# Gate projections in the norm stretches, a four-wide Exp and one conv tap on ScalarE, in an eight-core decoder-layer kernel

**Profiler page.** The page is one execution under the profiler, slowest core; times in us unless marked ns, Lnnn a source line. Parts: engine busy times, 40 slices in busy tenths (PEclk is TensorE's granted clock), DMA queues, the critical chain, the costliest instruction groups (busy, mean ns, idle before and its releaser), DMA issues.

```text
span 2912.4 us, 57205 instructions; the slowest of 8 cores (2873.7 to 2912.4 us)
## 1 busy us (share of the span) xinstructions
PE 2099.9 (72%) x19157; PEld 1745.0 (60%) x19157; DVE 1710.1 (59%) x3570; ACT 1307.6 (45%) x3007; POOL 153.2 (5%) x281
## 2 busy tenths in 40 slices
PE   3755565676576969776877777876877697778777
PEld 2544444555465758655766657655766586657666
DVE  1534554755447765776567657666667656765632
ACT  1334564344423644365444553455436443654331
POOL 1100000000000000010001000100001000100000
PEclk8886675788887989788988898888988898889899
DMA  9996999397974726694467536772668266835544
GB/s 185 202 221 140 199 200 209 111 225 172 145 220 151 258 68 207 193 283 134 160 202 246 201 102 207 229 250 77 225 212 280 67 210 207 273 103 180 175 145 173
DMA packets 147402, 541.92 MB, mean 186 GB/s; under 512 B 18944, under 2 KB 21200, under 8 KB 146240
## 3 DMA queue, kind: packets, MB, share of 16 engines
q1 hardware_dynamic: 117648, 412.06, 43.1%
q0 software_dynamic: 29472, 126.19, 21.7%
HBM read 541.78 MB, written 75.83 MB: 212 GB/s over the span
## 4 chain that ended last, share of the span: by engine, by line
PE 43%; DVE 20%; DMA 16%; issue 10%; ACT 8%; DVEq 1%; SPq 0%; POOL 0%; ACTq 0%; POOLq 0%
PE PS L426 21%; DMA wslot<-scr 6%; PE PS L435 5%; PE PS L2055 4%; DMA wslot<-w_in 2%; DVE tmpA_p L1314 2%; DMA XF_p<-sgdn 2%; DMA scr<-wslot 2%; DMA WB_p<-cmv 2%; PE PS L1573 2%; DVE hnT_p L410 1%; PE PS L833 1%; PE PS L1574 1%; ACT xn_p L386 1%; DMA mkp<-OG_p 1%
## 5 line engine op out<-in xcount | busy, mean ns | idle before, releaser
L426 PE MATMUL PS<-hnT_p,wslot 128*128 128x256 bf16 x7424 | 959.3, 293 | 157.8 <-DMA wslot<-scr 55.3
L426 PEld LDWEIGHTS PS<-hnT_p,wslot 128*128 128x128 bf16 x7424 | 764.7, 105 | 309.1 <-issue 178.0
L1314 DVE SCALAR_TENSOR_TENSOR tmpA_p<-CIN_p,CF,tmpA_p 128x256 f32<-128x256 f32 x576 | 279.0, 484 | 62.1 <-DVE tmpA_p L1314 2.3
L2164 DVE TENSOR_TENSOR FA_p<-tmpA_p,PS 128x256 bf16<-128x256 f32 x176 | 73.1, 419 | 190.6 <-PE PS L426 119.9
L2055 PE MATMUL PS<-wslot,FA_p 128*128 128x256 bf16 x1408 | 163.5, 273 | 11.8 <-DVE FA_p L2164 7.0
L1573 PE MATMUL PS<-WA_p,WB_p 128*128 128x128 bf16 (+1 forms) x512 | 108.0, 267 | 74.0 <-ACT WA_p L1677 34.9
L2055 PEld LDWEIGHTS PS<-wslot,FA_p 128*128 128x128 bf16 x1408 | 135.8, 98 | 30.5 <-issue 15.1
L435 PE MATMUL PS<-wslot,FA_p 128*128 128x256 bf16 x1024 | 126.4, 275 | 17.9 <-DVE FA_p L1928 11.1
L418 PE MATMUL PS<-CB,xn_p 128*128 128x128 bf16 x400 | 40.1, 279 | 133.3 <-DVE xn_p L401 133.1
L2109 ACT ACTIVATE tmpA_p<-PS 128x256 f32<-128x256 f32 x176 | 66.8, 384 | 147.5 <-PE PS L426 146.9
L1311 DVE TENSOR_SCALAR tmpA_p<-CIN_p,CF 128x256 f32<-128x256 f32 x192 | 67.1, 350 | 106.1 <-ACT CIN_p L1251 105.9
(11 more groups left out here) (433 smaller groups left out, 4421.8 us busy)
## 6 DMA issues: line engine op xcount, KB each, us to landing
wslot<-scr SPq DMA_DIRECT2D x652, 512.0 KB, 4.9
wslot<-w_in POOLq DMA_DIRECT2D x36, 512.0 KB, 16.3
scr<-wslot SPq DMA_DIRECT2D x36, 512.0 KB, 11.2
XF_p<-cmk POOLq DMA_DIRECT2D x16, 1024.0 KB, 8.0
wslot<-scr SPq DMA_DIRECT2D x32, 384.0 KB, 5.4
ORX_p<-xp POOLq DMA_DIRECT2D x8, 1024.0 KB, 6.8
XF_p<-xp POOLq DMA_DIRECT2D x8, 1024.0 KB, 6.3
yp<-XF_p POOLq DMA_DIRECT2D x8, 1024.0 KB, 8.9
```

The source lines that it names most:

```text
L426: ins = E.e.matmul(pb(b, ntok), lhsT=wv(t, k, ncols, j * 128, 128), rhs=src[:, k * ntok:(k + 1) * ntok], start=(k == 0), stop=(k == nk - 1))
L1314: E.e.scalar_tensor_tensor(out=CACC[r][:], in0=CIN[cc % 8][:, i:i + TB], scalar=cw[:, i * 24 + cc:i * 24 + cc + 1], in1=CACC[r][:], op0=AL ...
L2164: E.e.tensor_tensor(out=P.FA[:, c * P.tb:(c + 1) * P.tb], in0=P.tmpA[c % 4][:], in1=pb(K.bank(key), P.tb), op=ALU.mult).then_inc(*K.to("ff ...
```

**Old kernel.**

| what | value |
| --- | --- |
| time, 3 runs | 2916.68 us median (2908.54 to 2917.49) |
| the profiled execution | 2913.93 us, span of the slowest core 2912.4 us |
| TensorE busy | 2099.9 us (72%) |
| VectorE busy | 1710.1 us (59%) |
| ScalarE busy | 1307.6 us (45%) |
| chain that ended last | PE 43%, DVE 20%, DMA 16%, issue 10%, ACT 8% |
| first conv tap, L1311 on DVE | x192, 67.1 us, 350 ns each |
| copy of a qkv chunk, L1251 on ACT | x192, 70.7 us, 372 ns each |
| HBM read, written | 541.78 MB, 75.83 MB: 212 GB/s over the span |

**Computes.**

```python
proj = (h @ w_in).astype(f32)                       # h = rmsnorm(x)
rq, rk, rv, rg, qkv, z, bb, aa, ga, gb = jnp.split(proj, _offsets(IN_SIZES), axis=-1)
...
y_a = (jax.nn.silu(rg) * o_r) @ w_branch_a          # o_r: retention, group-normed
full = jnp.concatenate([buf, qkv], axis=1)          # causal conv, CONV_W = 4
out = full[:, 0:t] * w[0]
for i in range(1, CONV_W):
    out = out + full[:, i:i + t] * w[i]
qkv = jax.nn.silu(out)
...
y_b = (rmsnorm(o_g) * jax.nn.silu(z)) @ w_branch_b  # o_g: gated delta rule
merged = jax.nn.sigmoid(ga) * y_a + jax.nn.sigmoid(gb) * y_b
x = x + merged @ w_out
# cross-attention of rmsnorm(x): 4 heads, 256 memory tokens; for a sample, its own cached keys and values
s = jnp.einsum('bthd,bmhd->bhtm', q, mk) * (X_HD ** -0.5)
p = jax.nn.softmax(s, axis=-1)
x = x + jnp.einsum('bhtm,bmhd->bthd', p, mv).reshape(b, t, D_MODEL) @ w_xo
x = x + (jax.nn.silu(h2 @ w_gate) * (h2 @ w_up)) @ w_down   # h2 = rmsnorm(x)
```

**Patch.**

- For blocks 1 to 7, the 8 tiles of ga and gb leave the projection. The 4 ga tiles are worked in the norm after the output projection of the block before, the 4 gb tiles in the norm after its cross-attention, in 4 turns each in place of 2. The weight plan follows. The last block's post part keeps 2 turns. In the diff, where only the ga norm and its ScalarE or TensorE side are shown, the gb norm is changed alike.
- What stays of the projection of these blocks is 12 qkv tiles and 8 gate tiles (rg, z), spread evenly. Block 0 stays as it was.
- The samples' cross-attention is cut in two. Blocks 3 to 6 take the keys of 4 sequences each, and their scores gather in one 128x32 tile; one Exp for the four stands in the mixers' first setup of that block. The values (casts and matmuls) of these four follow in the next block's projection, so in blocks 4 to 7. Key products and reductions are put behind single conv chunks.
- The first conv tap goes from VectorE to ScalarE, as a Copy with a scale out of PSUM, ahead of the copy that it did already. The tap's column (`cw[:, 72 + cc]`) is that of the last of the four taps; VectorE does the other three.

```diff
@@ -81,9 +81,24 @@
         W_IN_TILES.append((_k, _c0 + _o, min(WC, _n - _o), _o))
 KIND_TILES = {k: [t for t in W_IN_TILES if t[0] == k] for k in ("rq", "rk", "rv", "ba", "qkv")}
 GATE_TILES = [t for t in W_IN_TILES if t[0] in ("rg", "z", "ga", "gb")]
-PROJ_TILES = KIND_TILES["rq"] + KIND_TILES["rk"] + KIND_TILES["rv"] + KIND_TILES["ba"]
+FIRST_TILES = KIND_TILES["rq"] + KIND_TILES["rk"] + KIND_TILES["rv"] + KIND_TILES["ba"]
 for _i, _t in enumerate(GATE_TILES):
-    PROJ_TILES += KIND_TILES["qkv"][_i:_i + 1] + [_t]
+    FIRST_TILES += KIND_TILES["qkv"][_i:_i + 1] + [_t]
+EARLY_GATES = [t for t in GATE_TILES if t[0] in ("rg", "z")]
+LATE_GATES = {k: [t for t in GATE_TILES if t[0] == k] for k in ("ga", "gb")}
+LATER_TILES = KIND_TILES["rq"] + KIND_TILES["rk"] + KIND_TILES["rv"] + KIND_TILES["ba"]
+_g = 0
+for _i, _t in enumerate(KIND_TILES["qkv"]):
+    _n = (_i + 1) * len(EARLY_GATES) // len(KIND_TILES["qkv"])
+    LATER_TILES += [_t] + EARLY_GATES[_g:_n]
+    _g = _n
+PROJ_END = ("z", EARLY_GATES[-1][3])
+
+
+def proj_tiles(blk):
+    return LATER_TILES if blk else FIRST_TILES
+
+
 SMALL_AT = 1
 KN_AT = 19
 GN_TURN = 4
@@ -213,19 +228,23 @@
 def weight_plan():
 
     full = lambda W: [(W, 0, 8, h * WC, WC) for h in range(NQ)]
-    proj = [("w_in", 0, 8, c0, n) for _, c0, n, _ in PROJ_TILES]
+    w_in = lambda tiles: [("w_in", 0, 8, c0, n) for _, c0, n, _ in tiles]
+    proj = w_in(proj_tiles(0))
     branch = []
     for h in range(0, NQ, BR_TILES):
         branch += full("w_a")[h:h + BR_TILES] + full("w_b")[h:h + BR_TILES]
-    post = full("w_out") + full("w_xq") + full("w_xo")
-    for c0, n in FF_TILES:
-        post += [("w_gate", 0, 8, c0, n), ("w_up", 0, 8, c0, n)]
-    for h in range(NQ):
-        post += [("w_down", r0, nk, h * WC, WC) for r0, nk in DOWN_PARTS]
+    def post(last):
+        gates = lambda kind: [] if last else w_in(LATE_GATES[kind])
+        tiles = full("w_out") + gates("ga") + full("w_xq") + full("w_xo") + gates("gb")
+        for c0, n in FF_TILES:
+            tiles += [("w_gate", 0, 8, c0, n), ("w_up", 0, 8, c0, n)]
+        for h in range(NQ):
+            tiles += [("w_down", r0, nk, h * WC, WC) for r0, nk in DOWN_PARTS]
+        return tiles
     plan = full("w_xk") + full("w_xv") + proj + [("ph", n, 0, 0, 0) for n in range(1)] + branch
-    for _ in range(NBLK - 1):
-        plan += proj + post + branch
-    return plan + post, len(proj), len(branch), len(post)
+    for blk in range(1, NBLK):
+        plan += w_in(proj_tiles(blk)) + post(False) + branch
+    return plan + post(True), len(proj), len(branch), len(post(True))
 
 
 def weight_tiles():
...
@@ -565,14 +584,15 @@
         QRh = [fv(N0[g])[0:NS, :] for g in range(2)]; T1s = [fv(N0T[g])[0:NS, :] for g in range(2)]
         cs = fv(MOT[1][0])[0:NS, 0:256]
         EGd = [fv(MOT[1][1])[0:NS, g * 128:(g + 1) * 128] for g in range(2)]
-        Kc, Vc, Vcb, QB = XF, [fv(t) for t in (WA[0], WA[1], WB[0], WB[1])], hnT2, [fv(KtG), fv(VtG)]
+        Kc, Vc, Vcb, QB = XF, [fv(t) for t in (WA[0], WA[1], WB[0], WB[1])], hnT2, [[fv(KtG), fv(VtG)], [fv(rtl), fv(vnw)]]
         hd = lambda ap: ap.rearrange("p (h d) -> p h d", d=128)
         hb = lambda ap: ap.rearrange("p (h b) -> p h b", b=NS)
         xmid = nc.dram_tensor("xs_mid", [NS, D], F32, kind="Internal").ap()
         qmid = nc.dram_tensor("qs_mid", [NS, D], F32, kind="Internal").ap()
         PJ_KINDS = ("rq", "rk", "rv", "qkv", "ba")
         pj_key = lambda kind, o: (SB, kind, o, 0)
-        SEQS = {blk: list(range(*r)) for blk, r in ((3, (0, 4)), (4, (4, 7)), (5, (7, 10)), (6, (10, 13)), (7, (13, 16)))}
+        SEQS = {blk: list(range(4 * blk - 12, 4 * blk - 8)) for blk in range(3, 7)}
+        VSEQS = {blk + 1: s for blk, s in SEQS.items()}
 
         def pj_dst(kind, o, n):
             if kind == "rv":
@@ -960,49 +980,61 @@
                 E.wait_ge("xq", (SB, h))
                 E.e.dma_start(out=qmid[:, h * WC:(h + 1) * WC], in_=tmpA[h][0:NS, :]).then_inc(*K.to("s_qmid", h, 16))
 
-        def io_cache(E, b):
-
-            if b:
-                E.wait_ge("s_red", (b - 1, 1))
-            E.e.dma_start(out=Kc[:, :].rearrange("m (t d) -> m t d", d=D), in_=cmk[b].rearrange("(t m) d -> m t d", m=128)).then_inc(*K.to("s_kc", b, 16))
+        def io_keys(E, b):
+
             for n in range(2):
-                E.e.dma_start(out=QB[n], in_=qmid[b:b + 1, n * 512:(n + 1) * 512].partition_broadcast(128)).then_inc(*K.to("s_q", (b, n), 16))
+                if b >= 2:
+                    E.wait_ge("s_red", (b - 2, 1))
+                E.e.dma_start(out=QB[b % 2][n], in_=qmid[b:b + 1, n * 512:(n + 1) * 512].partition_broadcast(128)).then_inc(*K.to(f"s_q{b % 2}", (b, n), 16))
+            for mt in range(2):
+                if b:
+                    E.wait_ge("s_red", (b - 1, mt))
+                E.e.dma_start(out=Kc[:, mt * D:(mt + 1) * D], in_=cmk[b][mt * 128:(mt + 1) * 128, :]).then_inc(*K.to(f"s_kc{mt}", b, 16))
+
+        def io_values(E, b):
             if b:
                 E.wait_ge("s_vcb", (b - 1, 3))
             for n in range(4):
-                E.e.dma_start(out=Vc[n], in_=cmv[b][n // 2 * 128:(n // 2 + 1) * 128, n % 2 * 512:(n % 2 + 1) * 512]).then_inc(*K.to("s_vc", (b, n), 16))
+                E.e.dma_start(out=Vc[n], in_=cmv[b][n // 2 * 128:(n // 2 + 1) * 128, n % 2 * 512:(n % 2 + 1) * 512]).then_inc(*K.to(f"s_vc{n // 2}", (b, n), 16))
 
         def pe_soutput(E, b):
-            E.wait_ge("s_pm", b)
+            E.wait_ge("s_pm", b // 4); E.wait_ge("s_vcb", (b, 3))
             k = E.take(("sov", b), 1, "s_ox", b)
+            p = b % 4 * 8
             for ch in range(8):
                 for mt in range(2):
-                    E.e.matmul(pb(k, 1, ch), lhsT=Vcb[:, mt * D + ch * 128: mt * D + (ch + 1) * 128], rhs=Pm[:, mt * 4 + ch // 2: mt * 4 + ch // 2 + 1],
+                    E.e.matmul(pb(k, 1, ch), lhsT=Vcb[:, mt * D + ch * 128: mt * D + (ch + 1) * 128], rhs=Pm[:, p + mt * 4 + ch // 2: p + mt * 4 + ch // 2 + 1],
                                start=(mt == 0), stop=(mt == 1))
             for mt in range(2):
-                ins = E.e.matmul(pb(k, 4, 8), lhsT=ones_b[:], rhs=Pm[:, mt * 4: mt * 4 + 4], start=(mt == 0), stop=(mt == 1))
+                ins = E.e.matmul(pb(k, 4, 8), lhsT=ones_b[:], rhs=Pm[:, p + mt * 4: p + mt * 4 + 4], start=(mt == 0), stop=(mt == 1))
             ins.then_inc(*K.to("s_ov", b))
 
-        def act_sxattn(E, b):
-            E.wait_ge("s_vc", (b, 3))
+        def act_svalues(E, b, half):
+            E.wait_ge(f"s_vc{half}", (b, half * 2 + 1))
             if b:
                 E.wait_ge("s_ov", b - 1)
-            for n in range(4):
+            for n in (half * 2, half * 2 + 1):
                 E.e.activation(out=Vcb[:, n * 512:(n + 1) * 512], in_=Vc[n], func=AF.Copy).then_inc(*K.to("s_vcb", (b, n)))
-            E.wait_ge("s_red", (b, 1)); E.wait_ge("s_vcb", (b, 3))
-            E.e.activation(out=Pm[:, :], in_=SCs[:, :], func=AF.Exp, scale=XHD ** -0.5).then_inc(*K.to("s_pm", b))
-
-        def dve_sscore(E, b):
-            E.wait_ge("s_q", (b, 1)); E.wait_ge("s_kc", b)
-            if b:
-                E.wait_ge("s_pm", b - 1)
-            for n in range(4):
-                k = Kc[:, n * 512:(n + 1) * 512]
-                E.e.tensor_tensor(out=k, in0=k, in1=QB[n % 2], op=ALU.mult).then_inc(*K.to("s_pr", (b, n)))
-            for mt in range(2):
-                E.wait_ge("s_pr", (b, mt * 2 + 1))
-                E.e.tensor_reduce(out=SCs[:, mt * 4: mt * 4 + 4], in_=Kc[:, mt * D:(mt + 1) * D].rearrange("p (h d) -> p h d", d=XHD), axis=AXX,
-                                  op=ALU.add).then_inc(*K.to("s_red", (b, mt)))
+
+        def act_sexp(E, four):
+            E.wait_ge("s_red", (four * 4 + 3, 1))
+            if four:
+                E.wait_ge("s_ov", four * 4 - 1)
+            E.e.activation(out=Pm[:, :], in_=SCs[:, :], func=AF.Exp, scale=XHD ** -0.5).then_inc(*K.to("s_pm", four))
+
+        def dve_sscore(E, b, part):
+            mt = part // 2
+            E.wait_ge(f"s_q{b % 2}", (b, 1)); E.wait_ge(f"s_kc{mt}", b)
+            if b >= 4:
+                E.wait_ge("s_pm", b // 4 - 1)
+            if part % 2 == 0:
+                for n in range(2):
+                    k = Kc[:, mt * D + n * 512: mt * D + (n + 1) * 512]
+                    E.e.tensor_tensor(out=k, in0=k, in1=QB[b % 2][n], op=ALU.mult).then_inc(*K.to("s_pr", (b, mt * 2 + n)))
+                return
+            E.wait_ge("s_pr", (b, mt * 2 + 1))
+            E.e.tensor_reduce(out=SCs[:, b % 4 * 8 + mt * 4: b % 4 * 8 + mt * 4 + 4], in_=Kc[:, mt * D:(mt + 1) * D].rearrange("p (h d) -> p h d", d=XHD), axis=AXX,
+                              op=ALU.add).then_inc(*K.to("s_red", (b, mt)))
 
         def dve_soutput(E, b):
             k = K.bank(("sov", b))
@@ -1012,11 +1044,10 @@
             E.e.tensor_tensor(out=hb(Q.OGg[:, :])[:, :, b].rearrange("p (h c) -> p h c", c=2), in0=pb(k, 8).rearrange("p (h c) -> p h c", c=2),
```

(119 more changed lines are left out.)

**Effect.** Change in run time: -1.1%.

Against the kernel before, the changed kernel takes 0.9891 of its time (95% interval 0.9848 to 0.9935): some 32 us less, a gain of about 1%, where 85 us less (3%) were forecast and 2832 us was the predicted time. The profiled execution took 2879.75 us, a second one 2889.32 us. Two more executions of the four were disturbed (one die at a lower clock) and are left out of the ratio, so the plain median of all four, 2919.77 us, says nothing of the change.

The account below looks back on a forecast made before the run. Projections were taken as held by TensorE's matmuls, VectorE's conv and the sample's softmax. Savings of 63, 20, 30 and 14 us sum to 127 us; less 42 us given back, net 85 us: 2832 us, range 2780 to 2885 us.

Parts of the forecast that it names:

- a projection of 71 us: Blocks 4 to 6: TensorE needing about 62 us and VectorE 65.5 us, with gaps some 71 us, 21 us less each.
- 42 us were set aside: Time given back by gates, table loads and queued chain matmuls in the mixers: 6 us a block in seven blocks.
- the 15.3 us wait: In block 4's projection TensorE stood 15.3 us for the sample's Exp; all of it was to leave.
- Removing the gates from the projection: 8 gate tiles, 128 matmuls, leave a block's projection, taking 14.3 us of TensorE work with them.
- Blocks 1 and 2: Their projections, without sample work, were to lose about half of the 14.3 us of gate matmuls, 14 us together.
- The tap: One of four conv taps leaves VectorE: 67.1 us over eight blocks, 8.4 us of VectorE work a block.
- Block 7: Its projection keeps only the values and was to fall to TensorE's 62 us, 30 us less.
- Block 3: Its projection keeps the keys and loses the rest, 20 us less.
- The give-back in the mixers: The 14.3 us of gates move into the mixers' stretch, nearly filling 12.1 us of idle norms; cost 6 us a block.
- The way to a slower kernel: Gates and six table loads return in seven blocks, 154 us; cache-bound projections give only 80 us: 2991 us; slower 0.08.

**Why the prediction was right in its direction and too large in size.**

**The main cause of the small gain.** The forecast gave blocks 4 to 6 a projection of 71 us, 21 us less in each: 63 of the 127 us that all projections were to give. Measured, these three stayed at 92 us (91.9, 93.4, 92.0 before; 92.2, 92.5, 91.3 after). All projections gave 58.8 us, 26.4 us came back elsewhere where 42 us were set aside, and 32 us were left of 85. Two things kept the three at 92 us:

- About 10 us in each is a wait for the samples' value loads, and the change brought most of it. ScalarE waited 2 to 4 us a projection for them in the kernel before and 14 to 15 us after (means over the 8 cores). With these loads left out the three took 81.3 to 82.0 us. With the same loads issued in another order, each half as soon as its own buffer was cast, they took 83.2 to 84.2 us, 8.3 us less. The kernel then took 0.9844 of the time of before (0.9814 to 0.9874) beside 0.9891 (0.9848 to 0.9935). The loads share GpSimd's in-order queue with the keys and have one buffer, so a value load leaves only after VectorE's sum over the keys of the last sequence, and ScalarE's conv copies stand behind its arrival.
- The other 11 us are gaps of VectorE that the forecast left out. It took VectorE's 65.5 us of work and 5.5 us of gaps as the length; the gaps are 17 us. In the first 21 us of each projection (rotary parts, values, small gates) VectorE has only 11 us of work, and the conv stretch that follows, with 52.7 us of it, takes 58.5 us with the value loads left out. With the 2 us behind it that is 82 us.

**The steps that failed.** The forecast took the 15.3 us wait away with the sample's Exp, because the profile named the Exp as what ended it; and it put the wait for the value loads at nothing. The wait was three, one for each sequence. TensorE and ScalarE, from the kernel before (start us, us, what, and in brackets the idle time before it and who ended it):

```profile
1573.29 0.54 PE L980 MATMUL PS<-Pm_p,hnT_p 128*128 128x1 bf16 x16 [3.16 <-ACT Pm_p L993]
1593.44 0.56 PE L980 MATMUL PS<-Pm_p,hnT_p 128*128 128x1 bf16 x16 [7.40 <-ACT Pm_p L993]
1611.67 0.56 PE L980 MATMUL PS<-Pm_p,hnT_p 128*128 128x1 bf16 x16 [4.69 <-ACT Pm_p L993]
```

```profile
1571.53 1.28 ACT L993 ACT_TABLE_LOAD   x1 [1.59 <-DVE SCs_p L1004]
1589.42 1.15 ACT L991 ACTIVATE hnT_p<-WA_p 128x512 bf16<-128x512 f32 x2 [4.08 <-DMA WB_p<-cmv]
1609.92 1.28 ACT L993 ACT_TABLE_LOAD   x1 [1.08 <-DVE SCs_p L1004]
```

Behind the longest, 7.40 us, stands a wait of ScalarE for a load. Behind the other two stand casts, VectorE's sum and a table load. Each Exp with the table load ahead of it took 1.5 us, so 4.5 of the 15.3 us were the Exp's own. After the change TensorE still waits 9.4 us at the same matmuls (12 to 13 us as a mean over the 8 cores), now put down to the casts.

Why ScalarE's wait for the loads grew is seen in the traces: a load has less time. Before, the sum that lets the load go ended at 1571.4 us and ScalarE wanted the values at 1585.3 us, 13.9 us later; the load took 13.90 us and was 4 us late, as it was issued 4 us behind the sum. After, the second half's sum stands two conv chunks later in a sequence's six, and the first value cast two chunks earlier. So ScalarE wants the values 4.6, 4.9 and 4.6 us after the sum (from 1542.8 to 1547.4 us for the first), and the loads take 8.4, 7.2 and 7.1 us. These places were not moved back by themselves, so that this is the whole of it isn't shown; with only the issue of the loads changed the three projections lost 8.3 us each. Besides, a fourth sequence brings a third such wait.

The table loads did fall, from 11 in block 3's projection and 9 in each of blocks 4 to 7's to 3. In blocks 4 to 6 no gain of it is seen: with the gates alone put back these three took 98 to 100 us, 6 to 7 us more than before the change, although they had neither the Exps nor the first tap on VectorE. There the split and the tap cost more than they gave, and what the gates gave only made up for it.

**Removing the gates from the projection: right, but worth less than TensorE's share.** 14.3 us of matmuls left each of seven projections. With the gates alone put back, the projections got 42.5 us longer in all seven, 6.1 us a block, and block 3's only 0.8 us: that one goes at VectorE's pace, and TensorE had slack. The mixers gave 24.5 us back, so the gates were worth about 17 us net by the profile; the timed ratio without them, 0.9915 (0.9879 to 0.9950), does not tell this from nothing. Blocks 1 and 2 were forecast to lose 14 us together and lost 20.4 us (12.4 and 8.0), the tap included.

**The tap: right in VectorE's work, and in blocks 4 to 6 hidden.** VectorE's busy time in a projection fell by 8 us. With the tap alone put back, block 3's projection was 9.4 us longer, block 2's 5.5 us, those of blocks 4 to 6 only 2.4 us. With the value loads released earlier, putting it back cost 8.4 us there, so it was the late loads that hid it. In all seven projections it was worth 25.9 us by the profile, and the timed ratio without it was 0.9949 (0.9924 to 0.9975), which overlaps that of the whole change. It isn't free on ScalarE, which takes 464 ns where VectorE took 350 ns; the plain copy beside it takes 380 ns. The Trainium skill (ScalarE: Activation LUTs, What ACT_TABLE_LOAD costs) says that each pointer operand adds about 93 ns to an activation. The trace nearly agrees: the scaled copy takes 84 ns longer than the unscaled one.

**Block 7: too large.** Without keys it was to fall to TensorE's 62 us, 30 us less, and fell to 73.6 us, 18.2 us less. Leaving its value loads out changed 0.8 us. Its first 21 us are as long as elsewhere, and in the 50.5 us of its conv stretch VectorE is busy 34.9, TensorE 41.5 and ScalarE 44.7 us. ScalarE, left out of the sum, is the busiest; that it sets the pace was not tested.

**Block 3: right in size, and by another sum.** 18.8 us less against 20 forecast. The tap is 9.4 us of it and the gates 0.8 us; the rest, by subtraction some 8.6 us, is what the samples' new split takes away there (the values and the four Exps, with 8 table loads of 1.28 us).

**The give-back in the mixers: right in kind, smaller than feared.** 42 us were set aside; 24.0 us came, and 2.4 us behind the mixers in addition. With the gates back in the projection the mixers were 24.5 us shorter, so the gates are all of it. TensorE took on 12 to 15 us a block there and the stretch grew by 1.6 to 5.7 us. The idle time before the norms' transposes, 12.1 us for two norms, fell to 0.0. The table loads came to one more in each mixer stretch, 8 for 7. Each is 1.28 us. The Trainium skill (ScalarE: Activation LUTs, What ACT_TABLE_LOAD costs) gives 1283 ns for the load, which the trace has to the digit, and a drain of about 1380 ns beside it, which this trace does not show. ScalarE, from the kernel before:

```profile
1591.69 1.28 ACT L993 ACT_TABLE_LOAD   x1
1592.98 0.21 ACT L993 ACTIVATE Pm_p<-SCs_p 128x8 bf16<-128x8 f32 x1
1593.21 1.28 ACT L1190 ACT_TABLE_LOAD   x1
1594.51 0.66 ACT L1190 ACTIVATE Z_p<-PS 128x256 bf16<-128x256 f32 x2
```

Two switches with an Exp between them took 2.82 us in all.

**The way to a slower kernel did not come.** It had all 14.3 us of gates return in every mixer stretch, where 1.6 to 5.7 us came. Its other half, projections that sample caches hold, was half true, by the order of the loads and not by their volume.

**What stays open.** With the value loads released earlier, 4.0 us less of VectorE work shortened blocks 4 to 6 by 1.4 us each, where 4.4 us less shortened block 3 by 4.0 us. What stands behind VectorE there, some 59 us for the conv stretch, is not settled. The value loads are in it, as ScalarE's wait for them rose from 5 to 6 us when VectorE got faster; how much of it they are was not tested, nor was ScalarE's own work (45 us in that stretch). Whether the earlier release makes the whole kernel faster than the change isn't shown by the timed ratios, 0.9844 and 0.9891, as their intervals overlap; the 8.3 us a block come from the traces.

**What to carry to other kernels.**

When a wait is put down to a small instruction, take its single occurrences apart and look at what that instruction's engine was doing before each: a wait of 15.3 us that ended with an Exp each time was 4.5 us of Exp and table loads, and the rest was casts, a sum and a load. When an order is changed, look at every load whose release or whose use moves, and compare the time between the two with what the load takes; here it fell from 13.9 to 4.6 us, for loads of 7 to 8 us, and an Exp's gain was paid for with a wait. When busy times are added up to forecast a stage, add them for the part of the stage in which that engine has work, not for the whole of it. And when work is spread evenly over a stage, give each half of a buffer its own release and keep a load from standing in a queue behind another's wait: here that order alone was worth 8.3 us a block.

**What the runs showed of the hardware that was not expected.**

The volume of the loads was less of a limit than it looked. The kernel before had DMA at 0.82 of its share and 264 GB/s in block 4's projection. After the change it was at 0.77 and 252 GB/s with more cache bytes, and with the same bytes in another order 0.86 and 284 GB/s in 82 us.
